# Scores of two expert groups kept in SBUF, and the gate product of fetched experts moved to ScalarE

**Trace summary.** One profiled execution on the slowest core, in us unless ns is written; L12 is line 12 of the kernel. 1 busy time (PEld: TensorE's weight loads), 2 busy tenths in 40 slices (PEclk: granted clock), 3 DMA queues, 4 the chain that ended last, 5 costly groups with the idle time before them and its releaser, 6 DMA issues.

```text
span 3891.9 us, 57381 instructions
## 1 busy us (share of the span) xinstructions
PE 3771.2 (97%) x21920; PEld 3290.5 (85%) x21920; DVE 2111.6 (54%) x3552; ACT 1399.0 (36%) x2131; POOL 1978.0 (51%) x1520
## 2 busy tenths in 40 slices
PE   8999999999999999999999978999999987999998
PEld 7888778888888887788877767889999987999998
DVE  3212555220322056432124855439899968999997
ACT  4222253222322133432232433334477722333332
POOL 4444424444444442444443322546644465888885
PEclk9999999999999999999999988999999998999999
DMA  3222212222222221222223210234456699888885
GB/s 140 97 97 100 77 64 98 97 97 97 95 94 94 104 88 58 92 92 97 98 103 76 44 36 24 99 108 157 154 206 209 226 381 357 326 319 324 323 319 189
DMA packets 160292, 570.02 MB, mean 146 GB/s; under 512 B 19456, under 2 KB 85248, under 8 KB 105344
## 3 DMA queue, kind: packets, MB, share of 16 engines
q1 hardware_dynamic: 49392, 351.29, 25.7%
q10 hardware_dynamic: 96912, 115.76, 8.7%
q0 software_dynamic: 13824, 100.67, 6.3%
HBM read 510.93 MB, written 56.66 MB: 146 GB/s over the span
## 4 chain that ended last, share of the span: by engine, by line
issue 34%; POOL 26%; PE 24%; DVE 13%; ACT 1%; ACTq 1%; DMA 0%; POOLq 0%; DVEq 0%
POOL w_lo L563 25%; PE bank L1362 7%; PE bank L1364 7%; PE bank L1363 7%; DVE g_buf L3043 3%; DVE hot_parts L3025 2%; DVE hot_first L3026 1%; DVE hot_parts L3031 1%; DVE bank L3126 1%; DVE late_factor L3122 1%; DVE fetched L3116 1%; POOL fetched L657 1%; ACT w_hi L730 1%; DVE gk L2601 0%; PE bank L1904 0%
## 5 line engine op out<-in xcount | busy, mean ns | idle before, releaser
L563 POOL TENSOR_TENSOR w_lo<-raw,w_hi 128x512 fp32r<-128x512 f32 x1324 | 1807.6, 1396 | 1722.4 <-ACT w_hi L730 1695.0
L1362 PE MATMUL bank<-h_hi,w_hi 128*128 128x512 f32 (+1 forms) x3232 | 1235.9, 382 | 35.8 <-POOL w_lo L563 22.9
L1363 PE MATMUL bank<-h_lo,w_hi 128*128 128x512 f32 (+1 forms) x3232 | 1222.1, 378 | 0.0
L1364 PE MATMUL bank<-h_hi,w_lo 128*128 128x512 f32 (+1 forms) x3232 | 1222.1, 378 | 0.0
L730 ACT ACTIVATE w_hi<-raw 128x2048 fp32r<-128x2048 f32 x331 | 632.7, 1911 | 832.0 <-PE bank L1364 765.4
L1362 PEld LDWEIGHTS bank<-h_hi,w_hi 128*128 128x128 f32 x3232 | 609.9, 189 | 132.5 <-POOL w_lo L563 34.1
L1363 PEld LDWEIGHTS bank<-h_lo,w_hi 128*128 128x128 f32 x3232 | 610.1, 189 | 89.7 <-issue 3.4
L1364 PEld LDWEIGHTS bank<-h_hi,w_lo 128*128 128x128 f32 x3232 | 609.4, 189 | 88.8
L1362 PE MATMUL bank<-w_mix_hi,w_hi 128*128 128x416 f32 x1024 | 363.3, 355 | 16.0 <-DVE w_mix_lo L3071 15.0
L1364 PE MATMUL bank<-w_mix_hi,w_lo 128*128 128x416 f32 x1024 | 361.8, 353 | 0.0
L1363 PE MATMUL bank<-w_mix_lo,w_hi 128*128 128x416 f32 x1024 | 358.9, 350 | 0.0
(11 more groups left out here) (430 smaller groups left out, 4416.4 us busy)
## 6 DMA issues: line engine op xcount, KB each, us to landing
raw<-weights SPq DMA_DIRECT2D x331, 1024.0 KB, 4.8
s_store<-stage ACTq DMA_DIRECT2D x64, 416.0 KB, 4.7
g_store<-g_buf ACTq DMA_DIRECT2D x8, 3328.0 KB, 15.4
g_in<-g_store ACTq DMA_DIRECT2D x32, 832.0 KB, 6.7
s_in<-s_store ACTq DMA_DIRECT2D x32, 832.0 KB, 8.2
x<-x_in SPq DMA_DIRECT2D x4, 512.0 KB, 8.5
out<-x SPq DMA_DIRECT2D x8, 256.0 KB, 2.2
q_mask<-rows ACTq DMA_DIRECT2D x6, 256.0 KB, 4.3
```

The source lines that it names most:

```text
L563: pool.tensor_tensor(w_lo[:, slot, cols], raw[:, slot, cols], w_hi[:, slot, cols].bitcast(F32), ALU.subtract).then_inc(lo_written, 1)
L1362: pe.matmul(out_ap, w_hi[:, slot, cols], m_hi, start=start, stop=False)
L1363: pe.matmul(out_ap, w_hi[:, slot, cols], m_lo, start=False, stop=False)
L1364: return pe.matmul(out_ap, w_lo[:, slot, cols], m_hi, start=False, stop=stop)
```

**Starting point.**

- profiled execution: 3893.74 us, span 3891.9 us
- TensorE busy over the span: 97%
- 3400 to 3800 us: TensorE, VectorE, GpSimd, ScalarE busy: 399.2, 385.4, 336.8, 132.5 us
- 3120 to 3300 us: TensorE busy: 144.7 of 180 us, granted clock 0.73 to 1.00
- 3160 to 3240 us: share of the DMA engines: 1.00 to 1.01
- small gelu L1263, 3340 to 3840 us: 204 ns each
- factor L3098, 3340 to 3840 us: 639 ns each

**Computes.**

```python
def _peer(h, w_q, sub_keys, u_tab, v_tab):
    ...
    idx = jnp.take_along_axis(cand_idx, pos, axis=-1)
    gate = jax.nn.softmax(best, axis=-1)
    ...
    def block_fn(args):
        tb, ib, gb = args
        u = u_tab[ib]
        act = jax.nn.gelu(jnp.einsum("td,thkd->thk", tb, u).astype(jnp.float32), approximate=False)
        vv = v_tab[ib]
        return jnp.einsum("thk,thkd->td", (gb * act).astype(vv.dtype), vv)
```

**Modification.** The scores of groups 0 and 1 are written by ScalarE straight into `s_in`, where the value groups read them; they are neither stored nor loaded. For this the u tiles of these two groups come last, and the wait for the gates' stores, whose buffer `s_in` overlays, comes earlier. The product of gelu and gate moves from VectorE to ScalarE, as two copies with a scale, with a wait for the gelu ahead of them. In the value groups ScalarE's gelu and this product come after the group's second `split_hi`; before, the gelu came ahead of it. The loops over groups are one group shorter at each end.

```diff
@@ -67,6 +67,8 @@
 CHUNKS = DENSE // CHUNK
 AHEAD_TILES = 2 * GROUPS
 CHOICE_TILES = 6
+KEPT_GROUPS = 2
+STORED_TILES = AHEAD_TILES - 2 * KEPT_GROUPS
 
 
 PAIR_ROWS = ((0, 1, 16), (1, 3, 8), (4, 4, 4), (8, 8, 1))
@@ -376,7 +378,7 @@
 
 
         rows = nc.dram_tensor("rows", [2, TT * 2 * GH, P], F32, kind="Internal").ap()
-        s_store = nc.dram_tensor("s_store", [AHEAD_TILES, NKEYS, 2, DENSE], F32, kind="Internal").ap()
+        s_store = nc.dram_tensor("s_store", [STORED_TILES, NKEYS, 2, DENSE], F32, kind="Internal").ap()
 
         squares = [sq_ffn, sq_mix, sq_ffn, sq_ffn, sq_mix, sq_ffn, sq_second, sq_experts]
 
@@ -1159,18 +1161,22 @@
 
                     if e == 0:
                         act.wait_ge(sem("s_ahead_done"), n + 1 if i is None else i * 2 + (n + 1))
-                        if n >= 2:
+                        if 2 <= n < STORED_TILES:
 
                             there = 16 * (n // 2)
                             act.wait_ge(s_stored[n % 2], there if i is None else i * 16 + there)
                     else:
                         act.wait_ge(tile_used, TABLE_AT + n + 1 if i is None else i * 2 + (TABLE_AT + n + 1))
-                    c_st.up(act.activation(stage[:, n % 2, e, :], banks[e][:, 0:DENSE], ACT.Gelu))
+                    target = stage[:, n % 2, e, :]
+                    if n >= STORED_TILES:
+                        target = s_in[:, (n - STORED_TILES) // 2, 2 * (n % 2) + e, :]
+                    c_st.up(act.activation(target, banks[e][:, 0:DENSE], ACT.Gelu))
 
                 def store_tile(n, i=None):
-                    target = n if i is None else act.snap(i * 2 + n)
-                    c_st.held()
-                    act.dma_start(s_store[target], stage[:, n % 2]).then_inc(s_stored[n % 2], 16)
+                    if n < STORED_TILES:
+                        target = n if i is None else act.snap(i * 2 + n)
+                        c_st.held()
+                        act.dma_start(s_store[target], stage[:, n % 2]).then_inc(s_stored[n % 2], 16)
                     split_hi(TABLE_AT + n + 2, i)
 
                 def ahead(n, i=None):
@@ -1241,12 +1247,14 @@
                 def load_group(g, i=None):
 
                     source = g if i is None else act.snap(i * 2 + g)
-                    tile = 2 * g if i is None else act.snap(i * 4 + 2 * g)
+                    tile = 2 * (g - KEPT_GROUPS) if i is None else act.snap(i * 4 + 2 * (g - KEPT_GROUPS))
                     if g >= 2 or i is not None:
 
                         act.wait_ge(sem("weighed_written"), EG * (g - 1) if i is None else i * (2 * EG) + EG * (g - 1))
                     act.dma_start(g_in[:, g % 2].rearrange("p c e t -> p c (e t)"),
                                   g_store[source].rearrange("c j n -> j c n")).then_inc(landed[g % 2], 16)
+                    if g < KEPT_GROUPS:
+                        return
                     act.dma_start(s_in[:, g % 2].rearrange("p (a e) t -> p a (e t)", a=2),
                                   s_store[bass.ds(tile, 2)].rearrange("a j e t -> j a (e t)")).then_inc(
                                       s_landed[g % 2], 16)
@@ -1260,7 +1268,12 @@
 
                     at = since("slots_scored") + LATE_SLOTS + PER_GROUP * (g + 1)
                     act.wait_ge(sem("slots_scored"), at if i is None else i * (2 * PER_GROUP) + at)
-                    c_sg.up(act.activation(slot_gelu[:, g % 2, :], slot_score[:, g % 2, :], ACT.Gelu))
+                    act_local.step(act.activation(slot_gelu[:, g % 2, :], slot_score[:, g % 2, :], ACT.Gelu))
+                    at = g if i is None else i * 2 + g
+                    for j in range(PER_GROUP):
+                        ins = act.activation(slot_factor[:, g % 2, j:j + 1], slot_gelu[:, g % 2, j:j + 1], ACT.Copy,
+                                             scale=slot_gate[:, at, j:j + 1])
+                    c_sg.up(ins)
 
                 def early_step(g, i=None):
 
@@ -1268,30 +1281,38 @@
                         load_group(g + 1, i)
                     for e in range(EG):
                         chain(g, e, i)
-                        if e == EG - 1 and g > 0:
-                            gelu_fetched(g, i)
                         if e >= 2 and g > 0:
                             split_hi(v_tile(g - 1) + e, i, 4)
+                    if g > 0:
+                        gelu_fetched(g, i)
 
                 def looped(trips, g, body):
 
                     with act.Fori(0, trips) as i:
                         c_wh.loop(i, 2 * EG)
                         c_sg.loop(i, 2)
+                        act_local.loop(i, 2)
                         body(g, i)
                         body(g + 1, i)
-                    for c in (c_wh, c_sg):
+                    for c in (c_wh, c_sg, act_local):
                         c.end(trips)
 
 
                 def gelu_late(s):
 
                     act.wait_ge(sem("slots_scored"), since("slots_scored") + 2 * (s + 1))
-                    c_sg.up(act.activation(late_gelu[:, s % 2, :], late_score[:, s % 2, :], ACT.Gelu))
+                    act_local.step(act.activation(late_gelu[:, s % 2, :], late_score[:, s % 2, :], ACT.Gelu))
+                    for j in range(2):
+                        ins = act.activation(late_factor[:, s % 2, j:j + 1], late_gelu[:, s % 2, j:j + 1], ACT.Copy,
+                                             scale=late_gate[:, s, j:j + 1])
+                    c_sg.up(ins)
 
                 s = 0
                 for row in range(2 * (AHEAD_TILES - WINDOW_AT)):
                     n = WINDOW_AT + row // 2
+                    if n == STORED_TILES and row % 2 == 0:
+                        for b in range(2):
+                            act.wait_ge(stored[b], gates_stored_of(b))
                     stage_row(n, row % 2)
                     if row % 2:
                         store_tile(n)
@@ -1299,15 +1320,15 @@
                         gelu_late(s)
                         s += 1
                     if row == 2 * (AHEAD_TILES - WINDOW_AT) - 3:
-                        for b in range(2):
-                            act.wait_ge(stored[b], gates_stored_of(b))
                         load_group(0)
                 assert s == LATE_STEPS
                 early_step(0)
                 gelu_fetched(0)
                 for b in range(2):
-                    act.wait_ge(s_stored[b], 16 * GROUPS)
-                looped((GROUPS - 2) // 2, 1, early_step)
+                    act.wait_ge(s_stored[b], 16 * (STORED_TILES // 2))
+                early_step(1)
+                looped((GROUPS - 4) // 2, 2, early_step)
+                early_step(GROUPS - 2)
                 early_step(GROUPS - 1)
 
 
@@ -3060,7 +3081,11 @@
                     there = 16 * (g // 2 + 1)
                     if e == 0:
                         dve.wait_ge(sem(f"gates_landed{slot}"), there if i is None else i * 16 + there)
-                        dve.wait_ge(sem(f"s_landed{slot}"), there if i is None else i * 16 + there)
+                        if g < KEPT_GROUPS:
+                            dve.wait_ge(sem("s_staged"), 2 * STORED_TILES + EG * (g + 1))
+                        else:
+                            loaded = 16 * ((g - KEPT_GROUPS) // 2 + 1)
+                            dve.wait_ge(sem(f"s_landed{slot}"), loaded if i is None else i * 16 + loaded)
                     c_wg.up(dve.tensor_tensor(chunked(weighed[:, e % 2, :]), chunked(s_in[:, slot, e, :]),
                                               g_in[:, slot, :, e, :], ALU.mult))
 
@@ -3090,13 +3115,10 @@
                     c_ss.up(dve.scalar_tensor_tensor(u, u, 1.0, own, ALU.mult, ALU.mult,
                                                      accum_out=slot_score[:, g % 2, j:j + 1]))
 
-                def factor_fetched(g, i=None):
+                def await_factor(g, i=None):
 
                     done = since("slots_gelu") + LATE_STEPS + g + 1
                     dve.wait_ge(sem("slots_gelu"), done if i is None else i * 2 + done)
-                    at = g if i is None else i * 2 + g
-                    local.step(dve.tensor_tensor(slot_factor[:, g % 2, :], slot_gelu[:, g % 2, :], slot_gate[:, at, :],
-                                                 ALU.mult))
 
                 def add_fetched(g, j):
 
@@ -3119,8 +3141,6 @@
                 def add_late(s):
 
                     dve.wait_ge(sem("slots_gelu"), since("slots_gelu") + s + 1)
-                    local.step(dve.tensor_tensor(late_factor[:, s % 2, :], late_gelu[:, s % 2, :], late_gate[:, s, :],
-                                                 ALU.mult))
                     for j in range(2):
                         c_fa.held()
                         c_fa.up(dve.scalar_tensor_tensor(late_total, in_two(fetched[2 * late_set(s) + j][:, 1, :]),
@@ -3135,7 +3155,7 @@
                         if e + 2 < EG:
                             weigh(g, e + 2, i)
                             score_fetched(g, e, i)
```

(11 more changed lines are left out.)

**Outcome.** The edit cost 0.77% of the run time.

The changed kernel takes 3924.25 us (median of 4 runs) where the kernel before took 3892.73 us beside it: ratio 1.0077, 95% interval 1.0064 to 1.0089, so about 30 us slower. The profiled execution, at 3920.64 us the shortest of the four, spans 3918.8 us; before, the span was 3891.9 us.

A forecast was written before the change was run, and what follows sets the result against it. The prediction took TensorE, 99.8% busy, to bound the steady value groups, with waits at the crossing before them. From 3894 us it took 12 us off at the crossing and added 40 us in the groups: 3922 us, range 3874 to 3960.

The forecast's parts named there:

- The gelu behind the weight rounding: Steady value groups: VectorE's additions and everything behind them move later, 1.4 us per group, over 29 groups 40 us lost.
- as forecast (4 us): Steady value groups: VectorE's additions can begin only near 3510.6 instead of 3506.58, about 4 us later.
- Here the product itself costs TensorE nothing: Steady value groups: moving the gelu-gate product to ScalarE costs TensorE nothing in itself; only its changed place matters.
- The crossing and the late steps: From score tiles to value groups, near 3270 us: kept scores, lighter queues and late steps together save 12 us.
- 5 us for the wait: Crossing: with scores of groups 0 and 1 kept, only gates must land, so the wait shrinks by 5 us.
- 7 us for lighter queues and the late steps together: Crossing: fewer stores and loads in full queues, and late steps where the product sometimes holds VectorE: about 7 us less.
- The forecast's strongest way to the other side: Value groups: shifted VectorE work falls where GpSimd is idle, absorbing all 4 us: 3880 us; faster by over 0.2% had 0.24.

**Why the prediction came out right, and which of its terms were wrong.**

The forecast was 3922 us (3874 to 3960), slower; measured were 3924.25 us. The main cause is the one it named: ScalarE's gelu and product stand behind a weight rounding that waits for TensorE, so every value group gets its low parts late and takes 19.20 us instead of 18.31. With gelu and product put back ahead of that rounding, 19 of the 30 us went. But the terms were not the right sizes, and one step that was put at nothing was not nothing.

The runs give the time of a value group for either place of the gelu, with and without a product on VectorE (the kept scores, which some of these kernels have, left it at 18.30 us when they were tried alone):

| | product on VectorE | none there |
|---|---|---|
| gelu ahead of the rounding | 18.31 us (kernel before); 18.30 (products moved to ScalarE, a useless one left on VectorE) | 18.83 us (only the products moved); 18.58 (changed kernel with the gelu put back, in its shortest execution) |
| gelu behind it | 19.90 us (only the gelu moved) | 19.20 us (changed kernel) |

1. **The gelu behind the weight rounding, forecast at 40 us (1.4 us per group): the mechanism held, the size was too large for this kernel.** ScalarE's second rounding of a group waits until TensorE has left the previous group. With gelu and product behind it, VectorE's additions came 3.9 us later against TensorE's leaving the group, as forecast (4 us); the next weighing, ScalarE's roundings and GpSimd's subtraction moved with them, the last by 2.1 us, and TensorE, which had waited for low parts 4 times (20.2 us), did so 35 times (40.5 us). With the gelu put back ahead of the rounding and all else as changed, the ratio to the kernel before fell from 1.0077 to 1.0028: here the place costs 19 us, the end included, not 40. With only the gelu moved in the kernel before, it cost 55 us, 1.6 us per group; there VectorE's product waited as well, and behind 9 of TensorE's 14 waits of 1.9 us its granted clock fell, to a mean of 0.97 over 3400 to 3800 us. The cost of the place thus depends on what else stands there.

2. **"Here the product itself costs TensorE nothing": this step was wrong.** With the gelu ahead, taking VectorE's tiny product away cost about 19 us. With the product on ScalarE, the gelu ahead of the rounding and scores kept, the ratio was 1.0028; with the same kernel and a product on VectorE that nothing reads, it was 0.9978. The product's place in VectorE's list kept the two long additions out of GpSimd's way: with it they began 5.3 us after the start of the subtraction or behind its end, and its four pieces took 6.37 and 5.02 us; without it (only the product moved, 1.0036) they began 2.0 us after its start, the pieces took 7.38 us in that group, and TensorE waited for them. How it comes that so short an instruction settles this order is not shown by a run; that its presence does is. The product comes with a wait for its own end, and no run put a mere delay of that length in its place. Nor does it help everywhere: with the gelu behind the rounding, groups were shorter without it (19.20 us against 19.90, part of which is the clock). The Trainium skill (page "SBUF — State Buffer", section "Who interferes with whom") says that a VectorE instruction with two inputs in SBUF contends with a GpSimd instruction that reads SBUF. The trace of the changed kernel agrees: the 64 additions of two SBUF inputs took 1.29 to 2.21 us each, those of the late steps, with one input in PSUM, 1.29 us in all 32 cases, though 12 of their 16 pairs ran at least in part beside GpSimd's subtractions.

3. **The crossing and the late steps, forecast at 12 us less: the sign was right, the split was not.** The prediction counted 5 us for the wait and 7 us for lighter queues and the late steps together. Keeping the scores in SBUF alone measured 0.9996 (0.9986 to 1.0005), nothing that can be told from zero: TensorE's 15.0 us wait became 13.3 us, since the gates still had to land and VectorE's late steps ended no earlier. With the late product on ScalarE as well, and the value groups as good as before (with a useless product left on VectorE), the ratio was 0.9978 (0.9968 to 0.9988), 8.6 us less; by the difference of the two, 7 us, the late product brings the larger part once the scores are kept, though their intervals overlap by 0.0002. In the timeline of GpSimd and VectorE of the kernel before one sees why, and the tile's statistics (min, median, max in ns, first and last start) show that it was the rule:

```profile
3225.28 5.04 POOL L563 TENSOR_TENSOR w_lo<-raw,w_hi 128x512 fp32r<-128x512 f32 x4
...
3226.60 3.74 DVE L3122 TENSOR_TENSOR late_factor<-late_gelu,late_gate 128x2 f32<-128x2 f32 x1 [0.27 <-ACT late_gelu L1290]
```

```profile
L3122 DVE TENSOR_TENSOR late_factor<-late_gelu,late_gate x16: 160/3690/3754, 3144.2 to 3264.9; 128x2 f32<-128x2 f32 x16
```

   The product of two columns needs 0.16 us; here it began beside GpSimd's pieces and ended with the last of them, at 3230.34 against 3230.32. On ScalarE its two copies took 0.48 us in each step shown.

   It seems that the two parts need each other. With the products moved but the scores still stored, VectorE was done with the late steps early and then waited for the loads, in its timeline:

```profile
3276.63 1.09 DVE L3074 TENSOR_TENSOR weighed<-s_in,g_in 128x416 f32<-128x416 f32 x2 [10.78 <-DMA s_in<-s_store]
```

   With the scores kept alone, the first weighing started at 3276.11, with both parts at 3268.27 to 3273.94 in four traces, with neither at 3278.04 and 3280.40 in two. The spread among kernels that are the same up to there is large, so one trace of a kind, and with it the 7.4 us read from the changed kernel, is a rough measure.

4. **Not forecast: the end.** TensorE's last products need the sum of the fetched rows; the late gelu made the last additions end at 3881.82, TensorE waited 3.5 us for them, and behind the last rounding its mean granted clock was 0.80 (0.85 before). The end lost 7.7 us; how much of it is the clock no run shows.

That the number was hit so closely is luck. By the two traces -7.4 us at the crossing, +26.6 in the groups and +7.7 at the end make 26.9 us, where -12 and +40 make 28: a term that was 13 us too large, a gain that was 5 us too large and an end that was not forecast at all cancelled. The measured steps can also be laid out as -8.6 (late product and kept scores), +19 (VectorE's product gone) and +19 (place of the gelu). These add up to the 30 us by construction, since each is the difference between two neighbouring kernels, and in another order of the steps the sizes are others, as the 55 us show. The forecast's strongest way to the other side, that the whole delay would be absorbed, did not happen; even with the gelu ahead the groups were slower than before, 18.83 us, once VectorE's product was gone.

**What to carry to other kernels.**

Before a wait or a result is moved behind another instruction of an in-order engine, look at what releases that instruction: here it was TensorE's end of the previous group, which moved VectorE's additions by 3.9 us and with them ScalarE's roundings and GpSimd's subtraction by about 2. Where two engines collide, an instruction is not worth its own duration: in the late steps the small product cost 3.7 us where it needed 0.16, and in the value groups, with the gelu ahead, the same product saved 19 us in all by keeping longer ones apart, so each place needs a run of its own. A change of three parts is best measured part by part, and in pairs as well: the kept scores alone did nothing that can be measured, the move that helped the late steps cost 19 us in the groups, and the place of the gelu cost 19 or 55 us, depending on where the product stood.

**What the runs showed of the hardware that was not expected.**

- A VectorE instruction that collides with GpSimd can wait for several of its pieces in a row, not just the running one: the small product ended with the last of four (3.74 us, pieces of about 1.26 us), and a scoring of 1.22 us, started just ahead of four pieces, took 6.41 us when additions were moved behind the weighing.
- TensorE's granted clock stood at 1.00 behind all 30 waits of the changed kernel's groups, of 0.33 to 1.29 us. In the kernel with only the gelu moved it fell behind 9 of 14 waits of 1.86 to 1.91 us, and stayed at 1.00 behind the other 5. Where it fell, the engine ran for a while at the lower of its two levels (1.2 GHz): in one case a mean of 0.58 over 3.8 us, 13 matmuls, with matmuls of 0.55 us instead of 0.35. Such a wait costs more than its own length. What sets the two kinds apart no run shows.
- Executions of one kernel can lie 9 to 13 us apart: with gelu and product ahead of the rounding, one took 3897.5 us and seven took 3906.55 to 3910.51 us. Whether the collisions fell in another pattern there is not shown, since only the short one has a trace.
